# An opening with residual copies on VectorE and x loaded first, retention's transposes inside the gate's product, and the first branch tiles taken apart

## The chip, the core and the metric

One core of one Trainium2 chip runs the whole program. The time is device microseconds (us) of one execution. Engines are TensorE (PE), VectorE (DVE), ScalarE (ACT), GpSimd (POOL) and SyncE (SP), which issues all loads and stores.

## The reference

The input x has 1024 tokens of width 1024. What the change touches is the first block:

```python
mod = silu(c) @ w_ada + b_ada                 # six vectors: shift1, scale1, gate1, ...
h = rms_norm(x, g_pre_mix) * (1.0 + scale1) + shift1
xin, b_gate, c_gate, q, k, v, g = split(h @ w_in)
y_conv = short_conv_mixer(xin, b_gate, c_gate, conv_w)
y_ret = retention_mixer(q, k, v, g, positions) # 4 heads of 128, rotary q and k,
                                               # per-head norm, then silu(g) * o
mix = concatenate([y_conv, y_ret]) @ w_out
x = x + gate1 * rms_norm(mix, g_post_mix)
h = rms_norm(x, g_pre_mlp) * (1.0 + scale2) + shift2
x = x + gate2 * rms_norm(square(relu(h @ w_fc1)) @ w_fc2, g_post_mlp)
```

A second block follows (sparse attention with a selection of 256 keys, latent attention, gates, an MLP, a final norm). The change leaves it as it is, but for a bias table and two small constants of it that are prepared in the opening.

## The kernel before, in words

Activations stand in SBUF transposed: 8 chunks of 128 channels by 1024 tokens. Each product is done with operands split in a high and a low part (H and L for activations, WHI and WLO for weights), so a tile of 128 output channels takes, for each of 8 chunks k, three terms by two halves of 512 tokens: 48 matmuls (product, line 897). The matmuls of 512 columns follow each other at some 0.227 us. Output tiles are numbered w; tile w uses PSUM bank pair 0 or 4, and weight buffers w % 2.

**Weights.** SP loads tile w into RAW[w % 2] (load_w, line 599) once tile w - 2 is split. GpSimd splits tiles of the input projection (split, line 774): high part (line 780), then low part (782), after the product of tile w - 2 is done. For the output projection (w_out, tiles W_OUT0 = 28 and on) GpSimd splits only the first two; from the third on ScalarE makes the high part (high_part, line 1562) and GpSimd the low (low_part, line 790).

**Opening.** SP issues in this order: the identity, small constants, two vector tables; a mask constant (tri), the positions spread over 128 partitions (512 KB, ROT_S), the bias table TAB, the matrix REP; x in four pairs of blocks; two weight tiles; 16 tiles of w_ada (ADA_FIRST, m = 0 to 15, 512 KB each), of which m = 12 to 15 wait for a buffer; then decay tables, and the store of transposed x to a scratch (waits for all eight copies, s_xc). PE transposes x block by block into two PSUM pairs (block_transposed, 937). ScalarE squares block b and then copies transposed block b - 1 to X (lines 1503 to 1512), takes the root (1514), and VectorE makes the reciprocal, scales a block in place and adds one weighed w_ada tile (lines 1987 to 1994). PE then alternates the product of one odd w_ada tile with SILC (lines 952 to 958) with the transposes of one scaled block (964), which ScalarE copies to XN (1515 to 1517). After the modulations (2009 to 2012) ScalarE and VectorE write H and L chunk by chunk (1523, 2016 to 2025) and the first two tiles are computed side by side (opening_pair, 980). VectorE then reduces the rotary angles (2027 to 2033), ScalarE takes two sines (1526, 1527) and only then evicts tile 0 (line 1488), whose banks tile 2 needs.

**Retention.** Tiles come in groups q, k, v, g for each of four heads. After g's product ret_a (997) transposes v and the rotated k (16 transposes), waits for ScalarE's copy of the v tokens, and computes scores and block sums. ScalarE's order is: gate copy with Silu (1539), v tokens (1541), k tokens (1544). ret_b (1025) forms the head's output after the next q product, ret_c (1039) its sums of squares after k, spread (921) the inverse root after v; VectorE's ret_out (2068) then writes the head's chunk of Y. For the last head ret_b, ret_c and spread stand directly behind ret_a (1058 to 1060), with nothing between.

**Branch.** ScalarE copies Y's eight chunks to H, four before the last head's squares (1547, 1548), four after (1553 to 1556); VectorE makes L (low, 1940). Then come 16 half tiles of w_out (half_up, 1096, loop at 1130), 24 matmuls each, eight for each half of the tokens. SP loads four of their weight tiles; behind the fourth it waits for the last head's Y, issues the 4 MB reload of x (line 636) and then the other tiles (637). Each branch tile's squares are added up on VectorE, which waits for the reloaded x first (2258).

Of the kernel before, what the change touches and what calls it, by code (L numbers as in the profile page):

```python
# [138 lines left out]
def build(nc, x, positions, w_ada, w_in, w_out, w_fc1, w_fc2, positions_2, w_in_2, w_uq_2, w_ukv_2,  # L139
          w_branch_a_2, w_branch_b_2, w_out_2, w_ff1_2, w_ff2_2, rel_bias_2, vec, const, out):  # L140
    ctx = ExitStack()
    with ctx:
# [88 lines left out]
        FT = region("FT", K0 + 10240, S)  # L231

# [346 lines left out]
        def _(sp):  # L579
# [4 lines left out]
            tri = CONST_AT["tri"][0]  # L584
            sp.dma_start(STG[:, 2 * P:3 * P], const[:, tri:tri + P]).then_inc(s_const, 16)
            sp.dma_start(ROT_S[:, :].bitcast(I32), positions.partition_broadcast(P)).then_inc(s_rot, 16)
            sp.dma_start(TAB[0:BUCKETS, :], rel_bias_2).then_inc(s_tab, 16)
            c = CONST_AT["rep"][0]
            sp.dma_start(REP[:, :], const[:, c:c + P]).then_inc(s_tab, 16)
# [14 lines left out]
            for w in range(2):  # L604
                load_w(w, w_tile(w_in, 0, KC, W_IN[w][2], P), KC, P)
            for m in range(2 * KC):
                k = m // 2
                if m >= 12 and m % 2 == 0:
                    sp.wait_ge(s_msum, k - 5)
                elif m >= 12:  # L610
                    sp.wait_ge(s_scale, k - 5)
                c = D * ADA_GROUPS[1 - m % 2]
                sp.dma_start(ADA_FIRST[m % 12][:, :], w_ada[k * P:(k + 1) * P, c:c + D]).then_inc(s_ada_first[m % 12], 16)
            decay = CONST_AT["decay"][0]
# [158 lines left out]
        def _(pool):  # L773
# [13 lines left out]
            for w in range(W_OUT0 + 2):  # L787
                split(w % 2, w, w // 2 + 1, free=w >= 2)

            def low_part(w):  # L790

                pool.wait_ge(s_whi, w + 1)
                nc.gpsimd.tensor_sub(WLO[w % 2][:, :], RAW[w % 2][:, :], WHI[w % 2][:, :].bitcast(F32)).then_inc(s_w, 1)  # L793

# [15 lines left out]
            for w in range(W_OUT0 + 2, M1.w + 2):  # L810
# [80 lines left out]
        def _(pe):  # L891
# [38 lines left out]
            pe.wait_ge(s_const, 80)  # L930
            transpose(bank(7)[:, 0:NVA], STG[0:NVA, 0:P], NVA)
            transpose(bank(7)[:, NVA:NVA + NVB], STG[0:NVB, P:2 * P], NVB).then_inc(s_vt, 1)

            pe.wait_ge(s_tab, 32)
            mm(bank(6)[:, 0:8], REP[0:BUCKETS, :], TAB[0:BUCKETS, :], start=True, stop=True).then_inc(s_tp, 1)
# [15 lines left out]
            pe.wait_ge(s_dlt, 1)  # L951
# [27 lines left out]

            def opening_pair():  # L980
# [15 lines left out]

            def ret_a(h):

                pe.wait_ge(*reads(12 + 4 * h + 2))
                if h:  # L1000
                    pe.wait_ge(s_r_og, h)
                for t in range(NB):
                    last = transpose(bank(2, 2)[:, t * P:(t + 1) * P], R_VT[:, t * P:(t + 1) * P])
# [1686 lines left out]
```

## Time and profile before

| | us |
|---|---|
| median of 3 runs (lowest, highest) | 2899.28 (2897.71, 2907.05) |
| the profiled execution: its own time | 2898.13 |
| the profiled execution: its span | 2896.1 |
| PE busy | 2805.3 (97%) |
| VectorE busy | 1472.4 (51%) |
| GpSimd busy | 1031.9 (36%) |
| ScalarE busy | 742.9 (26%) |

Busy shares are of the whole span; a stage is read in the timeline, where each line gives start, duration, engine, source line, operation, what it writes and reads, how many instructions are merged, and in brackets how long the engine was idle before and what ended that. PEld is PE's weight load, SPq is SP's queue of DMA issues. The mean granted clock of PE was 0.991 of full speed.

### The profile page before, as it was taken

What the parts mean: (1) busy time and instruction counts of PE and PEld (TensorE: products, weight loads), DVE (VectorE), ACT (ScalarE), POOL (GpSimd) and SP (SyncE); (2) the same over time, 40 slices, a digit from 0 to 9 for tenths busy, and PEclk for the clock granted to TensorE, in tenths of its full rate; (3) what the DMA queues carried; (4) which work ended last, traced back from release to release, by engine and by line L of the source; (5) the groups of instructions that cost most, each with busy time, mean ns of one, the idle gap of its engine ahead of it and who ended that gap; (6) DMA issues with size and microseconds to landing.
All of it is one profiled execution on the core that took longest, in us unless ns stands there. A gap on an engine that the chain in (4) does not pass through costs nothing.

```text
span 2896.1 us, 36058 instructions
## 1 busy us (share of the span) xinstructions
PE 2805.3 (97%) x14772; PEld 2249.0 (78%) x14772; DVE 1472.4 (51%) x1829; ACT 742.9 (26%) x1094; POOL 1031.9 (36%) x451
## 2 busy tenths in 40 slices
PE   7999999999999999999999999899999999999998
PEld 4888888778888887776888466577887888888887
DVE  4853234652333334556999544996555423333324
ACT  5001124432111013454121456663111100011101
POOL 1433323454444444442132014001344434444434
PEclk9999999999999999999999999999999999999999
DMA  8531114223111123253132100002411111111112
GB/s 309 187 111 37 37 37 138 88 88 94 49 46 51 44 65 95 88 155 74 44 106 95 37 1 2 2 2 95 148 56 44 44 51 51 43 51 51 43 58 102
DMA packets 256235, 211.33 MB, mean 73 GB/s; under 512 B 23131, under 2 KB 240746, under 8 KB 255722
## 3 DMA queue, kind: packets, MB, share of 16 engines
q1 hardware_dynamic: 253082, 201.12, 22.6%
q10 hardware_dynamic: 3024, 8.39, 0.8%
q8 instruction: 93, 1.52, 0.2%
q14 instruction: 36, 0.29, 0.0%
HBM read 187.46 MB, written 20.97 MB: 72 GB/s over the span
## 4 chain that ended last, share of the span: by engine, by line
PE 79%; DVE 14%; ACT 3%; issue 2%; POOL 0%; DMA 0%; SPq 0%; ACTq 0%; DVEq 0%; POOLq 0%
PE PS L1161 18%; PE PS L1171 17%; PE PS L911 13%; PE PS L1107 9%; DVE MB L2439 6%; PE PS L1123 5%; PE PS L1408 3%; PE PS L895 3%; PE PS L1315 2%; PE PS L1373 2%; PE PS L1450 1%; DVE STEP L2543 1%; PE PS L1346 1%; DVE NMX L2577 1%; PE PS L1226 1%
## 5 line engine op out<-in xcount | busy, mean ns | idle before, releaser
L780 POOL TENSOR_TENSOR WHI<-RAW,ZERO 128x1024 fp32r<-128x1024 f32 x148 | 283.1, 1913 | 1160.6 <-PE PS L1161 284.9
L793 POOL TENSOR_TENSOR WLO<-RAW,WHI 128x1024 fp32r<-128x1024 f32 x112 | 270.1, 2412 | 476.6 <-ACT WHI L1566 476.6
L782 POOL TENSOR_TENSOR WLO<-RAW,WHI 128x1024 fp32r<-128x1024 f32 x148 | 406.8, 2749 | 11.6
L1680 ACT ACTIVATE RL<-PS 128x1024 f32<-128x1024 f32 x48 | 49.3, 1027 | 870.8 <-PE PS L1161 870.8
L911 PE MATMUL PS<-H,WHI 128*128 128x512 f32 x864 | 269.8, 394 | 2.4 <-DVE L L2592 0.9
L911 PE MATMUL PS<-L,WHI 128*128 128x512 f32 x864 | 267.3, 391 | 0.0
L911 PE MATMUL PS<-H,WLO 128*128 128x512 f32 x864 | 266.8, 390 | 0.0
L2354 DVE TENSOR_TENSOR FT<-RL 128x1024 f32<-128x1024 f32 x48 | 92.8, 1934 | 316.9 <-ACT RL L1680 316.9
L1566 ACT ACTIVATE WHI<-RAW 128x1024 fp32r<-128x1024 f32 x112 | 118.8, 1061 | 465.0 <-PE PS L1107 195.4
L1107 PE MATMUL PS<-H,WHI 128*128 128x512 f32 x512 | 202.1, 395 | 3.4 <-POOL WLO L793 1.9
L1107 PE MATMUL PS<-H,WLO 128*128 128x512 f32 x512 | 199.4, 390 | 0.0
L1107 PE MATMUL PS<-L,WHI 128*128 128x512 f32 x512 | 199.3, 389 | 0.0
L911 PEld LDWEIGHTS PS<-H,WHI 128*128 128x128 f32 x864 | 160.7, 189 | 38.2 <-issue 2.4
L911 PEld LDWEIGHTS PS<-L,WHI 128*128 128x128 f32 x864 | 162.7, 188 | 34.4
L911 PEld LDWEIGHTS PS<-H,WLO 128*128 128x128 f32 x864 | 162.7, 188 | 34.4
L2439 DVE TENSOR_SCALAR_CACHE_REDUCE MB<-SCO,CAND 128x384 bf16<-128x384 f32 (+2 forms) x198 | 174.3, 943 | 1.2
L2370 DVE TENSOR_TENSOR F2SUM<-F2SUM,PS 128x2048 f32<-128x2048 f32 x28 | 64.1, 2288 | 200.2 <-PE PS L1171 200.2
L1161 PE MATMUL PS<-A2H,WHI 128*128 128x512 f32 x512 | 157.8, 389 | 1.4 <-issue 1.4
L1161 PE MATMUL PS<-A2L,WHI 128*128 128x512 f32 x512 | 157.7, 389 | 0.0
L1161 PE MATMUL PS<-A2H,WLO 128*128 128x512 f32 x512 | 157.6, 389 | 0.0
L2577 DVE TENSOR_REDUCE NMX<-PS 128x1 f32<-128x128 f32 (+26 forms) x128 | 92.8, 725 | 123.8 <-PE PS L1318 110.1
L1171 PE MATMUL PS<-F2H,WHI 128*128 128x512 f32 x448 | 138.0, 389 | 1.3 <-ACT MS L1907 1.3
(375 smaller groups left out, 5487.1 us busy)
## 6 DMA issues: line engine op xcount, KB each, us to landing
RAW<-w_fc SPq DMA_DIRECT2D x96, 512.0 KB, 3.9
RAW<-w_ff SPq DMA_DIRECT2D x68, 512.0 KB, 3.6
RAW<-w_in SPq DMA_DIRECT2D x62, 512.0 KB, 3.9
ADA<-w_ada SPq DMA_DIRECT2D x32, 512.0 KB, 5.0
RAW<-w_out SPq DMA_DIRECT2D x24, 512.0 KB, 4.0
ADA_FIRST<-w_ada SPq DMA_DIRECT2D x16, 512.0 KB, 9.7
X<-x_scratch SPq DMA_DIRECT2D x2, 4096.0 KB, 12.2
GB<-gate_scratch SPq DMA_DIRECT2D x8, 1024.0 KB, 6.1
```

The costliest lines, as they stand in the source:

```text
L780: nc.gpsimd.tensor_add(WHI[j][:, 0:n], RAW[j][:, 0:n], ZERO[:, 0:1].to_broadcast([P, n])).then_inc(s_whi, 1)
L782: nc.gpsimd.tensor_sub(WLO[j][:, 0:n], RAW[j][:, 0:n], WHI[j][:, 0:n].bitcast(F32)).then_inc(s_w, 1)
L793: nc.gpsimd.tensor_sub(WLO[w % 2][:, :], RAW[w % 2][:, :], WHI[w % 2][:, :].bitcast(F32)).then_inc(s_w, 1)
L911: last = mm(bank(b + t), wt[:, k, :], half(a, (k + at) % KC, t), start=(k == 0 and n == 0), stop=(k == KC - 1 and n == 2))
L1107: last = mm(bank(w_bank(w)), wt[:, k, :], half(a, k, e), start=(k == 0 and n == 0), stop=(k == KC - 1 and n == 2))
L1123: last = mm(bank(w_bank(w) + c), wt[:, k, c * P:(c + 1) * P], half(a, k, e), start=(k == 0 and n == 0), stop=(k == 3 and n == 2))
L1161: last = mm(bank(b + t), wt[:, k, :], a[:, k * S + t * HALF:k * S + (t + 1) * HALF], start=(k == 0 and n == 0), stop=(k == KC - 1 and n == 2))
L1171: last = mm(bank(b + 2 * c + t), wt[:, k, c * P:(c + 1) * P], a[:, k * S + t * HALF:k * S + (t + 1) * HALF], start=(k == 0 and n == 0), st ...
L1566: A(WHI[w % 2][:, :], RAW[w % 2][:, :], ACT.Copy).then_inc(s_whi, 1)
L2354: V.tensor_tensor(FT[:, :], RL[i % 2][:, :], RL[i % 2][:, :], ALU.mult).then_inc(s_h32, 1)
L2439: V.tensor_scalar(mask(b), scores(b), CAND[:, b - 2:b - 1].bitcast(F32), 0.0, op, ALU.add, accum_out=REACH[:, b - 2:b - 1]).then_inc(s_dve, 1)
L2577: V.reduce_max(NMX[:, n % 2:n % 2 + 1], bank(2 * (n % 2), 2)[:, 0:w], AX, negate=True).then_inc(s_nm, 1)
```

## The change

Loading: five DMAs (tri, positions, TAB, REP and with them the semaphore counts) move from ahead of x to behind the w_ada tiles; the two weight tiles move between the w_ada tiles, ahead of m = 6 and m = 10. x's transposed blocks are copied to X by VectorE. ScalarE does squares alone, has a root of a constant ahead of them, and makes the high parts of the two first weight tiles. The bias product stands behind the modulation products, and VectorE's copies of its result and of two constants stand ahead of the angle reduction. In each head the 16 transposes are issued inside g's product, ahead of its chunks 3 and 5, and ScalarE copies the tokens before the gate. Behind the last head, the first two branch tiles (j = 0, 1) are issued in pieces around ret_b, ret_c and spread; terms 0 and 2 use H, term 1 uses L. The third branch tile is split by GpSimd into buffers WHIX and WLOX of its own. The diff, without blank and most unchanged lines, and dedented by eight:

```diff
@@ -229,6 +229,8 @@
+WHIX = region("WHIX", K0 + 8192, S, F32R)
+WLOX = region("WLOX", K0 + 10240, S, F32R)
@@ -581,12 +583,6 @@
-    tri = CONST_AT["tri"][0]
-    sp.dma_start(STG[:, 2 * P:3 * P], const[:, tri:tri + P]).then_inc(s_const, 16)
-    sp.dma_start(ROT_S[:, :].bitcast(I32), positions.partition_broadcast(P)).then_inc(s_rot, 16)
-    sp.dma_start(TAB[0:BUCKETS, :], rel_bias_2).then_inc(s_tab, 16)
-    c = CONST_AT["rep"][0]
-    sp.dma_start(REP[:, :], const[:, c:c + P]).then_inc(s_tab, 16)
@@ -601,16 +597,23 @@
-    for w in range(2):
-        load_w(w, w_tile(w_in, 0, KC, W_IN[w][2], P), KC, P)
+        if m in (6, 10):
+            w = (m - 6) // 4
+            load_w(w, w_tile(w_in, 0, KC, W_IN[w][2], P), KC, P)
+    tri = CONST_AT["tri"][0]
+    sp.dma_start(STG[:, 2 * P:3 * P], const[:, tri:tri + P]).then_inc(s_tab, 16)
+    sp.dma_start(TAB[0:BUCKETS, :], rel_bias_2).then_inc(s_tab, 16)
+    c = CONST_AT["rep"][0]
+    sp.dma_start(REP[:, :], const[:, c:c + P]).then_inc(s_tab, 16)
+    sp.dma_start(ROT_S[:, :].bitcast(I32), positions.partition_broadcast(P)).then_inc(s_rot, 16)
@@ -784,13 +787,22 @@
-    for w in range(W_OUT0 + 2):
-        split(w % 2, w, w // 2 + 1, free=w >= 2)
+    for w in range(2):
+        low_part(w)
+    for w in range(2, W_OUT0 + 2):
+        split(w % 2, w, w // 2 + 1)
+    w = W_OUT0 + 2
+    pool.wait_ge(s_raw[w % 2], 16 * loads(w))
+    pool.wait_ge(s_mm, w - 2)
+    nc.gpsimd.tensor_add(WHIX[:, :], RAW[w % 2][:, :], ZERO[:, 0:1].to_broadcast([P, S])).then_inc(s_whi, 1)
+    pool.wait_ge(s_whi, w + 1)
+    nc.gpsimd.tensor_sub(WLOX[:, :], RAW[w % 2][:, :], WHIX[:, :].bitcast(F32)).then_inc(s_w, 1)
@@ -807,7 +819,7 @@
-    for w in range(W_OUT0 + 2, M1.w + 2):
+    for w in range(W_OUT0 + 3, M1.w + 2):
@@ -927,12 +939,9 @@
-    pe.wait_ge(s_const, 80)
+    pe.wait_ge(s_const, 64)
-    pe.wait_ge(s_tab, 32)
-    mm(bank(6)[:, 0:8], REP[0:BUCKETS, :], TAB[0:BUCKETS, :], start=True, stop=True).then_inc(s_tp, 1)
@@ -948,7 +957,6 @@
-    pe.wait_ge(s_dlt, 1)
@@ -977,6 +985,9 @@
+    pe.wait_ge(s_tab, 48)
+    mm(bank(7)[:, 0:8], REP[0:BUCKETS, :], TAB[0:BUCKETS, :], start=True, stop=True).then_inc(s_tp, 1)
@@ -994,22 +1005,27 @@
+    def ret_turned(h, k):
+        if k == 3:
+            pe.wait_ge(*reads(12 + 4 * h + 2))
+            if h:
+                pe.wait_ge(s_r_og, h)
+            for t in range(NB):
+                last = transpose(bank(2, 2)[:, t * P:(t + 1) * P], R_VT[:, t * P:(t + 1) * P])
+            last.then_inc(s_r_vT, 1)
+        if k == 5:
+            pe.wait_ge(s_r_k, h + 1)
+            if h:
+                pe.wait_ge(s_ret_y, h)
+            else:
+                pe.wait_ge(s_mod, 1)
+            for t in range(NB):
+                last = transpose(bank(6, 2)[:, t * P:(t + 1) * P], R_KR[:, t * P:(t + 1) * P])
+            last.then_inc(s_r_kT, 1)
-        pe.wait_ge(*reads(12 + 4 * h + 2))
...
-        last.then_inc(s_r_kT, 1)
@@ -1044,7 +1060,7 @@
-            product(w)
+            product(w, ready=(lambda k, h=h: ret_turned(h, k)) if kind == "g" else None)
@@ -1055,9 +1071,38 @@
+    def first_tiles(j, k, terms):
+        w = W_OUT0 + j
+        hi, lo = k_n(WHI[w % 2], KC, P), k_n(WLO[w % 2], KC, P)
+        if k == 0 and 0 in terms:
+            pe.wait_ge(s_w, w + 1)
+            pe.wait_ge(*reads(w - 2))
+        pe.wait_ge(s_hi, KC + k + 1)
+        if 1 in terms:
+            pe.wait_ge(s_lo, k + 1)
+        for n in terms:
+            wt, a = ((hi, H), (hi, L), (lo, H))[n]
+            last = mm(bank(w_bank(w)), wt[:, k, :], half(a, k, 0),
+                      start=(k == 0 and n == 0), stop=(k == KC - 1 and n == 2))
+        if k == KC - 1:
+            last.then_inc(s_mm, 1)
+    for k in range(3):
+        for j in range(2):
+            first_tiles(j, k, (0, 2))
     ret_b(RET_HEADS - 1)
+    for j in range(2):
+        first_tiles(j, 3, (0, 2))
     ret_c(RET_HEADS - 1)
+    for k in range(3):
+        for j in range(2):
+            first_tiles(j, k, (1,))
     spread(RET_HEADS, 6)
+    first_tiles(0, 3, (1,))
+    first_tiles(1, 3, (1,))
+    for j, k in ((0, 4), (0, 5), (0, 6), (1, 4), (1, 5), (0, 7), (1, 6), (1, 7)):
+        first_tiles(j, k, (0, 1, 2))
@@ -1097,7 +1142,8 @@
-        hi, lo = k_n(WHI[w % 2], KC, P), k_n(WLO[w % 2], KC, P)
+        hi, lo = (WHIX, WLOX) if w == W_OUT0 + 2 else (WHI[w % 2], WLO[w % 2])
+        hi, lo = k_n(hi, KC, P), k_n(lo, KC, P)
@@ -1127,9 +1173,8 @@
-    for h in range(16):
-        half_up(W_OUT0 + h, h // 8, (H, L), (lambda k: pe.wait_ge(s_lo, k + 1)) if h == 0 else None,
-                0 if h >= 8 else None, h - 8)
+    for h in range(2, 16):
+        half_up(W_OUT0 + h, h // 8, (H, L), None, 0 if h >= 8 else None, h - 8)
@@ -1496,25 +1541,27 @@
+    A(ACC[:, 0:1], ones, ACT.Sqrt, bias=eps, scale=1.0 / D)
-    for b in range(NB + 1):
...
-        if b:
-            act.wait_ge(s_xt, b)
-            block_copied(X, b - 1).then_inc(s_xc, 1)
+    for b in range(NB):
+        if b % 2 == 0:
+            act.wait_ge(s_x[b // 2], 16)
+        if b >= 2:
+            act.wait_ge(s_xsq, b - 1)
+        A(SQ[b % 2][:, :], XT[:, b * D:(b + 1) * D], ACT.Square, accum_out=SSQ[:, b:b + 1]).then_inc(s_xsq, 1)
     for b in range(NB):
         act.wait_ge(s_xnt, b + 1)
         block_copied(XN, b).then_inc(s_xnc, 1)
+        if b in (4, 6):
+            w = (b - 4) // 2
+            act.wait_ge(s_raw[w], 16)
+            A(WHI[w][:, :], RAW[w][:, :], ACT.Copy).then_inc(s_whi, 1)
@@ -1536,24 +1583,23 @@
-            copy_out(w, R_G[:, :], ACT.Silu)
...
             A(R_KTOK[:, :], bank(6, 2), ACT.Copy, scale=KDEC[:, h:h + 1]).then_inc(s_r_ktok, 1)
+            copy_out(w, R_G[:, :], ACT.Silu)
-                for k in range(4):
+                act.wait_ge(s_ret_y, RET_HEADS - 1)
+                for k in range(KC - 1):
-    for k in range(4, KC):
-        if k == KC - 1:
-            act.wait_ge(s_ret_y, RET_HEADS)
-        A(chunk(H, k), chunk(Y, k), ACT.Copy).then_inc(s_hi, 1)
+    act.wait_ge(s_ret_y, RET_HEADS)
+    A(chunk(H, KC - 1), chunk(Y, KC - 1), ACT.Copy).then_inc(s_hi, 1)
@@ -1634,11 +1680,11 @@
-    act.wait_ge(s_whi, W_OUT0 + 2)
+    act.wait_ge(s_whi, W_OUT0 + 3)
-        if i < 7:
+        if 0 < h and i < 7:
@@ -1950,11 +1996,10 @@
-    dve.wait_ge(s_tp, 1)
-    V.tensor_copy(DLT[:, :], bank(6)[:, 0:8]).then_inc(s_dlt, 1)
-    dve.wait_ge(s_const, 80)
-    link(V.tensor_copy(IDB[:, :], ident))
-    link(V.tensor_copy(TRB[:, :], STG[:, 2 * P:3 * P]))
+    for b in range(NB):
+        dve.wait_ge(s_xt, b + 1)
+        V.tensor_copy(X[:, :].rearrange("p (k s) -> p k s", k=KC)[:, :, b * P:(b + 1) * P],
+                      bank(2 * (b % 2), 2).rearrange("p (k s) -> p k s", k=KC)).then_inc(s_xc, 1)
@@ -2024,6 +2069,11 @@
+    dve.wait_ge(s_tp, 1)
+    V.tensor_copy(DLT[:, :], bank(7)[:, 0:8]).then_inc(s_dlt, 1)
+    dve.wait_ge(s_tab, 48)
+    link(V.tensor_copy(IDB[:, :], ident))
+    link(V.tensor_copy(TRB[:, :], STG[:, 2 * P:3 * P]))
```

## Rows read from the trace of the kernel before

**Rows 1.** Opening: SP's timeline; the issues of the first w_ada tiles (min/median/max ns).

```profile
2.79 0.43 SPq L586 DMA_DIRECT2D ROT_S<-positions  x1
4.20 2.47 SPq L591 DMA_DIRECT2D XT<-x  x4
L613 SPq DMA_DIRECT2D ADA_FIRST<-w_ada x16: 328/432/4314, 13.5 to 33.6; - x16
```

**Rows 2.** x's landing; rate in 1.5 us slices from 0; the last w_ada tile (33.6).

```profile
DMA to landing us min/median/max: 6.0/9.1/12.2
...
GB/s 0 79 178 273 297 410 415 421 423 407 407 313 289 345 412 410 401 415 415 407 410 407 412 410 407 410 399 544 478 393 371 524 459 393 117 265 382 415 379 312
...
ADA_FIRST<-w_ada SPq DMA_DIRECT2D x1, 512.0 KB, 9.2
```

**Rows 3.** Timeline of the opening, PE, ScalarE and VectorE.

```profile
10.21 6.39 PE L895 MATMUL PS<-IDN,XT 128*128 128x128 f32 x32 [2.00 <-DMA XT<-x]
...
25.92 1.28 ACT L1514 ACT_TABLE_LOAD   x1
...
27.86 1.15 DVE L1993 TENSOR_SCALAR XT<-XT,RS 128x1024 f32<-128x1024 f32 x1
...
29.06 1.70 PE L895 MATMUL PS<-IDN,XT 128*128 128x128 f32 x8 [3.03 <-DVE XT L1993]
...
48.71 1.88 PE L956 MATMUL PS<-ADA_FIRST,SILC 128*1 128x512 f32 x4
...
50.52 1.09 PE L895 MATMUL PS<-IDN,XT 128*128 128x128 f32 x8
```

**Rows 4.** VectorE's copies out of PSUM at line 2253 (min/median/max ns, first and last start).

```profile
L2253 DVE COPY Y<-PS x8: 1218/1225/1225, 561.2 to 669.0; 128x1024 f32<-128x1024 f32 x8
```

**Rows 5.** Timeline: a constant's cast in the opening, and the end of the angle reduction.

```profile
8.58 0.23 DVE L1957 CAST TRB<-STG 128x128 bf16<-128x128 f32 x1
...
77.84 2.38 POOL L780 TENSOR_TENSOR WHI<-RAW,ZERO 128x1024 fp32r<-128x1024 f32 x1 [49.39 <-PE PS L991]
...
78.50 2.27 DVE L2030 TENSOR_SCALAR CT<-CT 128x1024 f32<-128x1024 f32 x1
...
83.96 0.70 PE L911 MATMUL PS<-H,WHI 128*128 128x512 f32 x2 [0.82 <-ACT CX L1488]
```

**Rows 6.** Timeline: the scores' first matmuls of heads 0 and 1.

```profile
246.08 2.02 PE L1016 MATMUL PS<-R_QR,R_KR 128*128 128x128 f32 x16 [0.37 <-ACT R_VTOK L1541]
...
303.76 2.02 PE L1016 MATMUL PS<-R_QR,R_KR 128*128 128x128 f32 x16 [1.71 <-ACT R_VTOK L1541]
```

**Rows 7.** Timeline of the tail behind the last head.

```profile
417.78 2.35 POOL L782 TENSOR_TENSOR WLO<-RAW,WHI 128x1024 fp32r<-128x1024 f32 x1
...
424.87 4.62 DVE L1943 TENSOR_TENSOR L<-Y,H 128x1024 fp32r<-128x1024 f32 x4
...
425.06 0.94 PE L1032 MATMUL PS<-R_SD,R_VTOK 128*128 128x128 f32 x4 [2.36 <-issue]
...
430.31 1.02 ACT L1550 ACTIVATE R_SQ<-PS 128x1024 f32<-128x1024 f32 x1 [6.55 <-PE PS L1035]
...
438.02 1.21 DVE L2071 TENSOR_TENSOR Y<-R_OG,PS 128x1024 f32<-128x1024 f32 x1
...
441.64 0.50 PE L1107 MATMUL PS<-H,WHI 128*128 128x512 f32 x1 [0.86 <-DVE L L1943]
```

**Rows 8.** Landing of x's reload (issued 439.32) and of the next tile's weights (issued 446.42); a branch tile's split.

```profile
X<-x_scratch SPq DMA_DIRECT2D x1, 4096.0 KB, 12.4
...
RAW<-w_out SPq DMA_DIRECT2D x1, 512.0 KB, 6.9
...
442.86 1.06 ACT L1566 ACTIVATE WHI<-RAW 128x1024 fp32r<-128x1024 f32 x1 [2.53 <-PE PS L1107]
...
444.00 2.40 POOL L793 TENSOR_TENSOR WLO<-RAW,WHI 128x1024 fp32r<-128x1024 f32 x1 [23.87 <-ACT WHI L1566]
```

More of the change, by code:

```diff
@@ L994, in opening_pair @@
                         last.then_inc(s_mm, 1)
-            def ret_a(h):
-                pe.wait_ge(*reads(12 + 4 * h + 2))
[L1000 to L1003, printed above, removed]
-                last.then_inc(s_r_vT, 1)
-                pe.wait_ge(s_r_k, h + 1)
-                if h:
-                    pe.wait_ge(s_ret_y, h)
-                else:
-                    pe.wait_ge(s_mod, 1)
-                for t in range(NB):
-                    last = transpose(bank(6, 2)[:, t * P:(t + 1) * P], R_KR[:, t * P:(t + 1) * P])
-                last.then_inc(s_r_kT, 1)
+            def ret_turned(h, k):
[15 more added lines that the diff above has]
+                    last.then_inc(s_r_kT, 1)
+            def ret_a(h):
                 pe.wait_ge(s_r_q, h + 1)
@@ L1501, in block_copied @@
                          bank(2 * (b % 2), 2).rearrange("p (k s) -> p k s", k=KC), ACT.Copy)
-            for b in range(NB + 1):
-                if b < NB:
-                    if b % 2 == 0:
-                        act.wait_ge(s_x[b // 2], 16)
-                    if b >= 2:
-                        act.wait_ge(s_xsq, b - 1)
-                    A(SQ[b % 2][:, :], XT[:, b * D:(b + 1) * D], ACT.Square, accum_out=SSQ[:, b:b + 1]).then_inc(s_xsq, 1)
-                if b:
-                    act.wait_ge(s_xt, b)
-                    block_copied(X, b - 1).then_inc(s_xc, 1)
+            for b in range(NB):
[4 more added lines that the diff above has]
+                A(SQ[b % 2][:, :], XT[:, b * D:(b + 1) * D], ACT.Square, accum_out=SSQ[:, b:b + 1]).then_inc(s_xsq, 1)
             act.wait_ge(s_xsq, NB)
```

## The prediction

> **What bounds the kernel now.** The page's busy table says TensorE (PE) is busy 97% of the span, so an edit pays only where PE stands idle, or runs on the low clock. The timelines of three stretches show where that is.
>
> Opening, 0 to 59 us. SP issues the positions and other tables ahead of x, whose issue starts at 4.20 [rows 1]. The first x pair lands 6.0 us later, the last after 12.2, and the DMA rate stays near 410 GB/s from then on; the last modulation-weight tile (m = 15), issued at 33.6, lands 9.2 us later, at 42.8 [rows 1, 2]. Meanwhile ScalarE alternates squares and copies of x until 25.90, loads the root table (1.28) and lets VectorE scale block 0 at 27.86, so the second transposes begin at 29.06 after 3.03 idle. The eighth ones end at 51.6 [rows 3].
>
> Retention. In each head PE waits for ScalarE's token copy after the gate's product: 0.37 us in head 0, 1.71 in head 1 and the same in heads 2 and 3 [rows 6].
>
> Tail, 415 to 460. After 2.36 idle, PE forms the last head's output in 5.2 us, first on the low clock; squares, roots, gating and the split of the last chunk follow, and the first branch tile's last chunk starts at 441.64 [rows 7].
>
> **Opening, part by part.** Five table DMAs leave the way of x. Its issue moves from 4.20 to 2.40 (1.8 us), and 0.72 MB less lies ahead (1.8 us at the steady rate [rows 2]; the two overlap). I take 1.9: pairs at 8.3 to 16.0 (bounds 0.9 and 3.0). VectorE copies each block instead of ScalarE. No row has this copy; the nearest is a copy of the same size out of PSUM, 1.22 [rows 4]. PE's first four blocks take 1.55 each, being on the low clock [rows 3]. The last x pair, at 16.0, sets the end: block 6 is transposed by 18.0 and copied by 19.3, block 7, transposed beside that copy, is copied by 20.5. ScalarE's eight squares at 1.05 end at 18.2, and its root table is loaded while x is awaited, so the root is ready first. Reciprocal, scaling: transposes start near 21.6 instead of 29.06, and after 0.5 us idle, so on the full clock, which saves about 1.8 more. That would be 9.2.
>
> But the loads cap it. From the last x (17.9) to m = 15 (42.8) the same bytes flow at the full rate before and after: 24.9 us. From 16.0 this gives 40.9, plus the last product (1.88) and transposes (1.09) with its start: 43.9, against 51.6. **Gain 7.7** (bounds 6.2 and 9.2). The high parts of the two first tiles on ScalarE (two of 1.06) fit between transposed blocks, as it works 1.02 of 2.83 us there; GpSimd's two low parts (2.4 each) end by 46, before PE wants them near 51. The moved tables go out behind m = 15, land by about 45, and PE asks for them near 48: nothing, but all of the lateness if that 3 us cover goes. The bias product hides in PE's wait for the first split chunk.
>
> The third bias copy and two casts now stand ahead of the angle reduction: two casts of about 0.23 each and the copy, 0.6 in all [rows 5]. They delay the sines and ScalarE's eviction behind them, for which PE waits until 83.96 already. There is more: the clamp took 2.27 us while GpSimd split a tile from 77.84; moved 0.6 later, the chain meets more of that. **Loss 1.0** (0.5 to 3).
>
> The Trainium skill ("SBUF — State Buffer", the port sides) says that VectorE in a two-port mode or with two SBUF inputs and GpSimd take one port pair exclusively, for a whole instruction. By it, the third reduction step, with two SBUF inputs, could itself be shut out, and the loss be near 3.
>
> **Retention, heads 0 to 2.** The 16 transposes stay on PE, now inside the gate's product. ScalarE's two copies happen under it, and the gate's copy with its table load leaves the way: 0.37 + 1.71 + 1.71 = **3.8 gained**. All later matmuls now queue behind the transposes' waits inside the product: at its fourth chunk the value copy is 3 us old; at its sixth (7 us in) VectorE's previous output, begun 0.3 us into the product, is 5 us old. Lower bound 3.0, if a few tenths per head stay.
>
> **Tail.** Let t = 0 be the end of the last gate product with its transposes inside (417.4 before, where they stood behind it). Both kernels do 3.6 us of retention products; after, at once. Then twelve matmuls of 0.227 for two branch tiles, on chunks that ScalarE copies at about 1 us each from 1.3 on, all seven before the squares, which begin later than that at 10.7; the second tile's split ends at 4.65, because its high part waits for the gate product (417.78 + 2.35, counted from 415.5) [rows 7]. So PE waits 0.6, ends these at 7.0, and forms the head's output at full clock in 3.6 (5.2 before, and 2.36 idle before it). Squares at 10.7 to 11.7; sums to 13.7 under which k = 3 is placed; root, reciprocal 14.2; the spread, behind six matmuls, 15.0 to 16.8. On VectorE four low parts took 4.62; now GpSimd splits the third tile from 4.65 to 9, and two-input subtractions beside it stretch as the clamp did: 0.8 late at the gating. That puts gating at 18.5 to 19.7 and the last chunk's low part at 22.1; nine matmuls remain. Two tiles end at 24.2. Before, the first ended 0.7 after 441.64 and the second 5.45 later: 447.8, which is 30.4. **6.2** so far.
>
> What is late next: x's reload is issued once gating is done, at 19.7, and takes 12.4; tile 4's weights are issued right behind it. Where these were issued 7 us after x they landed 1.6 us after it [rows 8], in the order of issue. Now: 19.7 + 12.4 + 1.6 = 33.7, plus high part 1.06 and low part 2.40 and their starts: tile 4 can begin at 37.3. PE finishes tile 3 at 24.2 + 10.9 = 35.1. It waits 2.2 us, so the tail gives **4.0** (bounds 1.5, with the clock dropping as after the 2.36 idle, and 6.5). The third tile's own buffers only make sure that it is ready at 24.2.
>
> The Trainium skill ("DMA: Bandwidth & Descriptors", Queues, rings and completion order) says that the descriptors of one issuing row start in order on each DMA engine. By that rule tile 4's weights cannot overtake x; the landings agree [rows 8].
>
> **Sum.** 7.7 - 1.0 + 3.8 + 4.0 = 14.5. Against the profiled execution (2898.1, its span 2896.1) that is 2883.6; the runs' median is 1.2 above it, so I predict 2885 in its terms. PE bounds most of the rest, which moves as a block.
>
> **Rivals.**
> A. *Loads set both ends.* x comes only 0.9 sooner, the small-packet weight tiles in the middle of the stream cost 1.5, tile 4's weights come 3 us later than assumed. Gains 5.0 - 1.0 + 3.3 + 1.0 = 8.3: 2891. For it: the saturated rate. Against it: unchanged bytes.
> B. *Slower: the low clock in the opening.* PE now works in short bursts between x pairs and copies. If it keeps 1.2 GHz through the eight modulation steps, each costs about 1.9 more (seven of them 13.6), and if the opening pair of 96 matmuls also stays there, 17 more. Half of the time worked on the low clock is lost, so the 14.5 are eaten once it lasts 29 us longer than today; with all 30.6 lost the time is 2915. Against it: PE rose to full clock in the midst of x blocks with such gaps [rows 3], within 6.4 us.
> C. *Ports.* Page "SBUF — State Buffer" as above; told by rows, subtractions and reductions that meet GpSimd lose a whole GpSimd instruction (clamp 2.27). One more in the angle chain and one in the tail: 14.5 - 2 - 1 = 11.5, so 2888.
> D. *No wait at tile 4*, x's reload sharing the engines with the weights: 14.5 + 2.2 and 1.3 of stretch not met: 18, so 2881.
> That the change does nothing (table DMAs hidden anyway) is excluded by the 3.03 and 1.71 idles.
>
> **Numbers.** Forecast 0.60, A 0.11, B 0.04, C 0.13, D 0.12. Over 0.3% (8.7 us, about what a measurement can tell from no change): faster (forecast, C, D) 0.85; within: A, 0.11; slower: B, 0.04. The range of the forecast with C and D and most of A is 2879 to 2891.
>
> **What would show it.** Last transposes of the opening ending near 44; PE full clock in them; no PE wait before the retention scores; GpSimd's third split beside stretched low parts; one PE wait of about 2 us before the fifth branch tile. Wrong if PE waits for the tables, or if an opening at 44 is not still there at the third product, 7 us earlier than 83.96.

## The result, and the profile after

The kernel after takes 2893.61 us (median of 11 runs, 2888.44 to 2896.73); the kernel before, on the same chip, 2900.32 (11 runs, 2895.55 to 2907.05). The ratio is 0.9973, 95% interval 0.9965 to 0.9981: faster by some 0.27%, small but clear of the scatter: 6.7 us between the medians, 8.4 between the means (2900.67 and 2892.25). The forecast was 14.5 faster, and 2893.61 lies outside its range. The profiled execution of the kernel after took 2896.73, its span 2894.7: the slowest of its eleven, so it shows only 1.4 of the gain at its end. The stages have to be read one by one, and in the first 1100 us they can be.

**Opening.** The timeline of the opening in the kernel after (start, duration, engine, line, operation, idle before in brackets), which answers to [rows 3]:

```profile
9.49 1.23 DVE L2001 COPY X<-PS 128x1024 f32<-128x1024 f32 x1 [9.49 <-PE PS L907]
11.16 8.46 DVE L2001 COPY X<-PS 128x1024 f32<-128x1024 f32 x7 [0.45 <-PE PS L907]
...
20.57 1.09 PE L907 MATMUL PS<-IDN,XT 128*128 128x128 f32 x8 [0.41 <-DVE XT L2038]
...
35.45 1.88 PE L964 MATMUL PS<-ADA_FIRST,SILC 128*1 128x512 f32 x4 [1.40 <-DMA ADA_FIRST<-w_ada]
...
42.92 1.09 PE L907 MATMUL PS<-IDN,XT 128*128 128x128 f32 x8
...
51.35 1.19 PE L1002 MATMUL PS<-H,WHI 128*128 128x512 f32 x2 [3.16 <-DVE L L2070]
```

VectorE's copy takes 1.23, the second transposes begin at 20.57, on the full clock after 0.41 idle (29.06 and 3.03 before), and the last of them end at 44.01 (forecast 43.9). A modulation product, the sixth, waits 1.40 for its load (m = 11), which is PE's last wait for a load: from there the last three products follow each other 2.83 apart. The last tile, m = 15, lands at 40.7, and PE comes to it at 41.11. The opening pair's first matmul is at 51.35, where the kernel before has it at 58.95: 7.6 gained.

**Rotary chain.** VectorE, GpSimd and PE behind it, which answer to [rows 5], and below them the windows view of PE (busy and count, granted clock, DMA share, GB/s):

```profile
67.72 5.32 DVE L1997 SCALAR_TENSOR_TENSOR CT<-ROT_C,CT 128x1024 f32<-128x1024 f32 x3
...
69.94 2.01 POOL L783 TENSOR_TENSOR WHI<-RAW,ZERO 128x1024 fp32r<-128x1024 f32 x1 [24.32 <-PE PS L1002]
...
73.07 2.77 DVE L2080 TENSOR_SCALAR CT<-CT 128x1024 f32<-128x1024 f32 x1
...
79.02 1.01 PE L923 MATMUL PS<-H,WHI 128*128 128x512 f32 x2 [3.79 <-ACT CX L1533]
```

The chain of waits has the third of the three steps by itself:

```profile
70.23 2.81 DVE CT L1997
```

```profile
79.00:84.00 5.00, 4.98 (x15) 0.66 0.10 13
```

The three reduction steps take 5.32, where they took 3.75 before; the third one, begun 0.3 behind GpSimd's high part, takes 2.81 where the other two take 1.24. The clamp takes 2.77. The third product starts at 79.02 instead of 83.96, so 4.94 of the 7.6 are left. It starts after 3.79 idle and on the low clock: the chain of waits has its 144 matmuls at 34.48 us, and at 32.92 before. That leaves 3.38. Counted from the opening pair, the steps start 16.37 behind it, and 15.77 before the change: 0.60 later. GpSimd's high part starts 18.59 behind it, and 18.89 before: PE's clock rose a little sooner in the pair, so GpSimd came 0.3 earlier. Before the change the third step was 0.6 ahead of GpSimd.

**Retention.** The scores no longer wait. Heads 1 and 2 in the timeline, which answer to [rows 6]:

```profile
298.04 1.95 PE L1032 MATMUL PS<-R_QR,R_KR 128*128 128x128 f32 x16
...
353.84 1.95 PE L1032 MATMUL PS<-R_QR,R_KR 128*128 128x128 f32 x16
```

They are 55.80 apart; before, two heads were 57.66 apart (303.76 and 361.42). The q product of head 3 starts 7.66 earlier than before: 4.28 gained in three heads (forecast 3.8).

**Tail.** The last gate product ends at 409.65 (t = 0 of the forecast). The timeline, which answers to [rows 7, 8], then two stretches of PE's windows, then the landings:

```profile
414.36 0.50 PE L1086 MATMUL PS<-H,WHI 128*128 128x512 f32 x1 [0.74 <-POOL WLO L785]
...
415.33 7.46 DVE L1989 TENSOR_TENSOR L<-Y,H 128x1024 fp32r<-128x1024 f32 x4
...
416.24 3.21 POOL L805 TENSOR_TENSOR WLOX<-RAW,WHIX 128x1024 fp32r<-128x1024 f32 x1
...
420.31 1.03 ACT L1598 ACTIVATE R_SQ<-PS 128x1024 f32<-128x1024 f32 x1 [2.81 <-PE PS L1051]
...
425.24 2.97 PE L937 MATMUL PS<-IDN,RS 128*128 128x128 f32 x16
...
428.25 1.22 DVE L2121 TENSOR_TENSOR Y<-R_OG,PS 128x1024 f32<-128x1024 f32 x1 [0.85 <-PE PS L937]
...
434.34 0.47 PE L1153 MATMUL PS<-H,WHIX 128*128 128x512 f32 x1
...
448.38 0.80 PE L1153 MATMUL PS<-H,WHI 128*128 128x512 f32 x1 [2.87 <-POOL WLO L793]
```

```profile
420.00:430.00 10.00, 9.82 (x54) 0.83 0.00 0
...
440.00:450.00 10.00, 7.13 (x29) 0.89 0.46 131
```

```profile
X<-x_scratch SPq DMA_DIRECT2D x1, 4096.0 KB, 13.6
...
RAW<-w_out SPq DMA_DIRECT2D x1, 512.0 KB, 14.8
```

In the forecast's time: squares at 10.66 (10.7), gating from 18.6 to 19.8 (18.5 to 19.7), the two first tiles done at 24.7 (24.2). Then tile 4's weights, issued at 429.94, land at t = 35.1 (33.7), and tile 4 starts at 38.7 (37.3) after 2.87 idle. Its stretch of 117 matmuls, up to the chain sums, takes 28.15 in the chain of waits; on the full clock the same 117 take 26.82 (first experiment). PE was on the low clock once more, between 420 and 430 (0.83): the 16 transposes that spread the inverse roots take 2.97, and VectorE's gating waits 0.85 for them. The chain sums (line 1112) start at 476.52, and at 485.48 before: 8.96 in all, of which the tail gave 1.3.

Up to some 1110 us PE works through as before, and 9.1 of the gain are there. Behind that no step is changed, but this execution has more stretches of low clock: the granted clock is 0.98 between 1100 and 1300 where the kernel before has 1.00, 0.93 in 1600 to 1700 (0.97), 0.91 in 1800 to 1900 (0.95). The offset falls in the same stretches, to 5.7 by 1270 and, after a rise to 7.3, to 1.3 between 1620 and 1920, and then stays.

### The profile page after: what moved, and what is told of

Read it like the earlier page. It is cut to its first block, busy times and chain, and to the rows that moved or that the text cites. A ratio compares the mean times of both kernels' runs of the same rounds, so it can differ in the third digit from the quotient of the medians.

```text
span 2894.7 us, 36076 instructions
## 1 busy us (share of the span) xinstructions
PE 2812.7 (97%) x14772; PEld 2252.9 (78%) x14772; DVE 1483.8 (51%) x1837; ACT 737.4 (25%) x1088; POOL 1030.2 (36%) x450
## 4 chain that ended last, share of the span: by engine, by line
PE 79%; DVE 14%; ACT 2%; issue 2%; SPq 1%; DMA 1%; POOL 1%; ACTq 0%; DVEq 0%; POOLq 0%
PE PS L1206 18%; PE PS L1216 17%; PE PS L923 13%; PE PS L1153 9%; DVE MB L2489 6%; PE PS L1169 5%; PE PS L1453 3%; PE PS L907 3%; PE PS L1360 2%; PE PS L1418 2%; PE PS L1495 1%; DVE STEP L2593 1%; PE PS L1391 1%; DVE NMX L2627 1%; PE PS L1271 1%
## 5 line engine op out<-in xcount | busy, mean ns | idle before, releaser
L923 PE MATMUL PS<-H,WHI 128*128 128x512 f32 x864 | 271.1, 395 | 5.4 <-ACT CX L1533 3.8
L923 PE MATMUL PS<-L,WHI 128*128 128x512 f32 x864 | 267.6, 391 | 0.0
L923 PE MATMUL PS<-H,WLO 128*128 128x512 f32 x864 | 267.1, 390 | 0.0
L1153 PE MATMUL PS<-H,WHI 128*128 128x512 f32 x488 | 194.5, 399 | 5.4 <-POOL WLO L793 4.8
L1153 PE MATMUL PS<-H,WLO 128*128 128x512 f32 x488 | 191.5, 392 | 0.0
L1153 PE MATMUL PS<-L,WHI 128*128 128x512 f32 x488 | 191.5, 392 | 0.0
## 6 DMA issues: line engine op xcount, KB each, us to landing
X<-x_scratch SPq DMA_DIRECT2D x2, 4096.0 KB, 13.6
```

The costliest lines, as they stand in the source:

```text
L923: last = mm(bank(b + t), wt[:, k, :], half(a, (k + at) % KC, t), start=(k == 0 and n == 0), stop=(k == KC - 1 and n == 2))
L1153: last = mm(bank(w_bank(w)), wt[:, k, :], half(a, k, e), start=(k == 0 and n == 0), stop=(k == KC - 1 and n == 2))
```

## The experiments

**Casts and the bias copy.** Theory: the third reduction step, 0.6 late behind two casts and a copy, meets GpSimd's split.

```diff
+            dve.wait_ge(s_tab, 48)
+            link(V.tensor_copy(IDB[:, :], ident))
+            link(V.tensor_copy(TRB[:, :], STG[:, 2 * P:3 * P]))
...
-            V.tensor_copy(DLT[:, :], bank(7)[:, 0:8]).then_inc(s_dlt, 1)
-            dve.wait_ge(s_tab, 48)
-            link(V.tensor_copy(IDB[:, :], ident))
-            link(V.tensor_copy(TRB[:, :], STG[:, 2 * P:3 * P]))
```

The casts move ahead of the modulations, where VectorE is idle, and the bias copy behind the clamp.

> The two constant casts stand in VectorE's idle time ahead of the modulations and the bias copy behind the angle reduction; all else as in the changed kernel, whose third product starts at 79.02, 27.67 us after the opening pair. Port theory (the chain met GpSimd's split of the third tile because it was 0.5 us late, and the idle of 3.79 us lowered PE's clock): the third product starts 25.0 us after the pair as before the change, near 76.4, its first matmuls at 1.2 GHz at most briefly, and everything behind is 2.6 + 1.5 = 4.1 us earlier. Rival (only the added instructions count, and the rest is chance or the clock alone): 0.5 us earlier.

Its timeline around the clamp:

```profile
67.18 3.74 DVE L1997 SCALAR_TENSOR_TENSOR CT<-ROT_C,CT 128x1024 f32<-128x1024 f32 x3
...
70.96 2.27 DVE L2079 TENSOR_SCALAR CT<-CT 128x1024 f32<-128x1024 f32 x1
...
70.18 2.49 POOL L783 TENSOR_TENSOR WHI<-RAW,ZERO 128x1024 fp32r<-128x1024 f32 x1 [24.62 <-PE PS L1002]
...
76.41 0.70 PE L923 MATMUL PS<-H,WHI 128*128 128x512 f32 x2 [0.94 <-ACT CX L1533]
```

The chain of waits then has the third product at 32.92, as before the change. The steps start 0.54 earlier (0.60, counted from the opening pair), and now the third begins before GpSimd does, runs in its usual time, and it is GpSimd's instruction that is stretched (2.49 for 2.01). The third product starts at 76.41, 2.6 earlier, and stays on the full clock, 1.56 more: 4.2 lost behind these three small instructions. The median is 2888.89 (2886.59 to 2892.59, 7 runs), ratio 0.9966 (0.9951 to 0.9981). The chain sums start 6.5 earlier, at 470.0; some 2.3 of that is that this execution's tail kept the full clock, even behind 2.8 idle at tile 4:

```profile
420.00:430.00 10.00, 9.42 (x49) 1.00 0.52 200
...
440.00:450.00 10.00, 7.16 (x32) 1.00 0.35 106
```

**GpSimd waits for the reduction.** The other side of the same collision: the third split waits for the clamp.

```diff
+            pool.wait_ge(s_red, 1)
```

> The changed kernel, but GpSimd starts splitting the third tile only once the angle reduction is done. Port theory: the reduction runs as without GpSimd, its three steps 3.75 us and the clamp 0.7 instead of 5.32 and 2.77; the sines end near 74; the third product then waits for the split instead, and starts near 76 instead of 79.02. Rival (the longer steps have another cause, such as the DMA writes or PE): steps and clamp stay at 5.3 and 2.8, and the third product starts near 80 or later, as its split now begins after 75.9.

```profile
67.53 3.75 DVE L1998 SCALAR_TENSOR_TENSOR CT<-ROT_C,CT 128x1024 f32<-128x1024 f32 x3
...
71.31 0.69 DVE L2081 TENSOR_SCALAR CT<-CT 128x1024 f32<-128x1024 f32 x1
...
72.09 1.89 POOL L783 TENSOR_TENSOR WHI<-RAW,ZERO 128x1024 fp32r<-128x1024 f32 x1 [26.65 <-DVE CT L2081]
```

With the casts left where they are, the steps take 3.75, the clamp 0.69 instead of 2.77, and the third product starts at 76.5, now behind GpSimd's low part. The later split costs something further on: PE waits 0.62 for GpSimd in the same product, at 99.19, and the chain sums start at 473.42, 3.1 earlier than in the kernel after and not 4.1. One run: 2893.62. The casts themselves cost tenths; their price is the meeting with GpSimd.

**Weights ahead of x's second load.** SP issues five branch tiles' weights before the reload instead of four:

```diff
-            for i in range(4):
+            for i in range(5):
...
-            for h in range(4, 16):
+            for h in range(5, 16):
```

> The changed kernel, but the fifth branch tile's weights are issued ahead of x's reload. Queue theory (the fifth tile waits 2.87 us because its weights land behind 4 MB of x, and the clock falls in that idle): no wait before the fifth tile, which starts near 445.3 instead of 448.38, full clock behind, and the first chain sums near 472 instead of 476.5: 4.4 us gained. Rival (GpSimd or ScalarE is late anyway, or the sixth tile's weights, now behind x, take over the wait): under 1.5 us gained, with a wait of 2 to 3 us one tile later.

The chain of waits there has no wait left ahead of the fifth tile:

```profile
434.15 37.67 PE PS L1153 x165
471.82 0.79 PE PS L1112 x8
```

The chain sums come 4.7 earlier: 2.87 of wait, 1.3 of low clock, some tenths of starts. The last gate product ends within 0.2 of where it did, so from there to the chain sums it is 62.4, and 66.9 in the kernel after. Median 2885.2 (2884.64 to 2888.27, 5 runs), ratio 0.9950 (0.9933 to 0.9966). x's reload, now issued with one tile more ahead of it, is not missed. The ratio is 6.6 us better than that of the kernel after (0.9973), more than the 4.7 that the stage shows; the rest is scatter.

**PE kept at work in the third product's wait.** 24 transposes of the identity into a free bank stand in the wait.

```diff
+                    if w == 2:
+                        for _ in range(24):
+                            transpose(bank(2)[:, 0:P], ident)
```

> The changed kernel with 24 transposes of the identity into a free bank between the opening pair and the third product; no result uses them. Clock theory (3.79 us idle lowers the clock, which costs the third product 1.5 us): the third product starts at 79.0 as before but runs at 2.4 GHz throughout, 144 matmuls in 32.9 instead of 34.5 us, 1.5 us gained behind it. Rival (the slow matmuls behind the wait come from contention with VectorE and GpSimd): still 34.5 us.

```profile
76.44 2.79 PE L907 MATMUL PS<-IDN 128*128 128x128 f32 x24
78.98 0.71 PE L923 MATMUL PS<-H,WHI 128*128 128x512 f32 x2
```

The third product starts at 79.0 as before, but for another reason, so this run does not set the clock apart as it was meant to. Its opening pair starts at 51.99, 0.64 later, and GpSimd's split 19.31 behind the pair: now the third step is ahead of it, with the casts still in place, and is not stretched (PE was on the low clock for longer in this pair, and GpSimd waits for one of its tiles). ScalarE's eviction is over at 77.44, and what holds the product until 79.0 are the transposes themselves.

```profile
68.36 3.74 DVE L2000 SCALAR_TENSOR_TENSOR CT<-ROT_C,CT 128x1024 f32<-128x1024 f32 x3
...
71.30 2.55 POOL L783 TENSOR_TENSOR WHI<-RAW,ZERO 128x1024 fp32r<-128x1024 f32 x1 [25.60 <-PE PS L1002]
...
76.44 1.00 ACT L1536 ACTIVATE CX<-PS 128x1024 f32<-128x1024 f32 x1
```

Without them PE would have waited about 1 us and not 3.79. The 144 matmuls take 32.9, and the chain sums start at 475.1, 1.4 earlier. One run: 2892.13.

The twelve traces together (before, after and the ten runs of experiments) tell more than this one. In all six where GpSimd's high part began ahead of the third step (by 0.11 to 0.59), that step took 2.80 to 2.87 us; in all six where it began behind (by 0.35 or more), 1.22 to 1.23. And where PE waited 3.67 to 4.07 us ahead of the third product (six runs) its 144 matmuls took 34.33 to 34.53, where it waited 0.82 to 1.00 (three runs) 32.92 to 33.14, beside the same VectorE and GpSimd instructions. Every run agrees with the low clock coming from the long wait, but none fills that wait alone.

**The second input tile's weights last.** They are asked for behind m = 15 instead of m = 10.

```diff
-                if m in (6, 10):
-                    w = (m - 6) // 4
-                    load_w(w, w_tile(w_in, 0, KC, W_IN[w][2], P), KC, P)
+                if m == 6:
+                    load_w(0, w_tile(w_in, 0, KC, W_IN[0][2], P), KC, P)
...
+            load_w(1, w_tile(w_in, 0, KC, W_IN[1][2], P), KC, P)
```

ScalarE's high part of that tile moves behind its last opening step with it.

> The second input-projection tile's weights are asked for behind the last modulation tile (m = 15) instead of behind m = 10, so 0.5 MB less lies ahead of that modulation tile. Theory (the forecast's cap): the modulation products of the opening are paced by the loads, so 0.5 MB at the steady rate, about 1.3 us, comes off: the last second-transposes end near 41.6 (42.9 in the changed kernel) and the opening pair's first matmul starts near 50.0 (51.35). Rival: the pace is set by VectorE and ScalarE between the modulation steps, or the second tile's own split becomes late: start at 51.3 or later, with a PE wait for GpSimd's low part. In both the third product still waits for ScalarE's angle copy; by the theory it starts no earlier than 78, since the reduction chain there is tied to GpSimd's split and the casts ahead of it.

```profile
41.13 1.09 PE L907 MATMUL PS<-IDN,XT 128*128 128x128 f32 x8
...
50.69 1.19 PE L1002 MATMUL PS<-H,WHI 128*128 128x512 f32 x2 [2.95 <-DVE L L2071]
```

```profile
40.00:52.00 12.00, 8.72 (x48) 0.70 1.01 420
```

The last transposes come 1.8 earlier (1.3 expected): the loads do set them. The pair comes only 0.7 earlier (1.35 expected). PE's granted clock between 40 and 52 is 0.70, where it was 0.85 in the kernel after, and the 16 small products of line 985 alone take 3.08, where they took 1.94: that is the 1.1 that is missing. One run: 2892.98.

**The change's three parts, undone one by one.** First the branch tiles: no interleaving of the two first tiles with the last head, the third tile in the shared buffers, H copied as before. Its core:

```diff
-            for k in range(3):
-                for j in range(2):
-                    first_tiles(j, k, (0, 2))
...
-            for h in range(2, 16):
-                half_up(W_OUT0 + h, h // 8, (H, L), None, 0 if h >= 8 else None, h - 8)
+            for h in range(16):
+                half_up(W_OUT0 + h, h // 8, (H, L), (lambda k: pe.wait_ge(s_lo, k + 1)) if h == 0 else None, 0 if h >= 8 else None, h - 8)
```

> The changed kernel with its branch-tile part alone undone (first two tiles not interleaved ahead of the last head's output, third tile in the shared buffers, chunks of H copied as before); opening and transposes stay changed. Theory (the branch-tile part came to nothing, because tile 4 waits for weights that land later, and PE falls to the low clock after that wait): opening pair 51.35, third product 79.0, last gate product ends near 409.7, and the chain sums start near 476.0 to 477, where the changed kernel has 476.5, so the time is within 1 us of it in this stretch; the 1.3 gained in the tail were head 3's wait for the token copy (1.71). Rival (the forecast's sum): the branch-tile part is worth 4.0 less that 1.7, so undoing it costs 2.3: chain sums near 478.8. A second rival: the transposes in the gate's product cost the tail something that the branch-tile part hides: chain sums past 480.

In this execution the opening pair is at 53.0, 1.7 later than in the kernel after, from a low clock in the opening; the last gate product ends at 411.15 and the chain sums start at 479.14. From the one to the other are 68.0, and 66.9 in the kernel after: the branch part is worth 1.1, against 2.3 by the forecast (its 4.0 less head 3's 1.7). Both stretches hold low clock, though (0.87 of full speed from 410 to 450 here, 0.93 in the kernel after); the first experiment, whose tail kept the full clock, has 64.6, 3.4 less than this run. One run: 2887.43. The same kernel was then timed in six runs:

> The changed kernel with its branch-tile part alone undone, as in the earlier run, now timed in five rounds, because past 1060 us executions of one kernel differ by more than the part in dispute. Theory (the branch-tile part is worth nothing on balance): median within 3 of the changed kernel's 2893.6, and below it is as likely as above. Rival (the forecast's sum, worth 2.3 or more): median of 2895 or more. In the profile the last gate product ends about 60 us after the third one's start plus the same distances as in the changed kernel, and the chain sums start 66.4 to 67.7 after it (66.8 in the changed kernel).

Median 2888.81 (2882.97 to 2893.14, 6 runs), ratio 0.9955 (0.9942 to 0.9968), beside 0.9973 (0.9965 to 0.9981) with the part in place: no gain from it can be measured, rather the contrary. The 68.0 stand again (409.58 to 477.55). Its two profiled executions show what blurs all totals here. The chain of waits of the first and of the second:

```profile
429.79 49.35 PE PS L1116 x213
479.14 0.79 PE PS L1076 x8
```

```profile
428.17 49.38 PE PS L1116 x213
477.55 0.79 PE PS L1076 x8
```

And PE's windows behind 1590 us, again of the first and the second:

```profile
1590.00:1680.00 90.00, 82.12 (x426) 0.98 0.10 28
1800.00:1880.00 80.00, 67.47 (x885) 0.94 0.01 2
```

```profile
1590.00:1680.00 90.00, 82.17 (x382) 0.92 0.08 23
1800.00:1880.00 80.00, 69.20 (x847) 0.88 0.01 2
```

The second is 1.6 ahead at the chain sums and stays so until 1635 us; then it is 2.9 behind by 1686 and 5.4 behind by 1889, in the stretches where its clock is lower, and so its span ends 5.4 longer (2890.8 and 2885.4): one program, and 7 us between two executions.

Then retention: transposes behind the gate's product, and ScalarE's gate copy first again.

```diff
-                    product(w, ready=(lambda k, h=h: ret_turned(h, k)) if kind == "g" else None)
+                    product(w)
...
+                    copy_out(w, R_G[:, :], ACT.Silu)
...
-                    copy_out(w, R_G[:, :], ACT.Silu)
```

> The changed kernel with the retention part alone undone: the 16 transposes of each head stand behind the gate's product again, and ScalarE copies the gate ahead of the tokens and values. Theory: the waits for the token copy come back (about 0.4 in head 0, 1.7 in each later one), so the q products of heads 1, 2 and 3 start near 246.3, 304.0 and 361.6 (245.7, 301.6 and 357.4 in the changed kernel), and the chain sums start near 482 (476.5 plus 4.3 plus 1.7 of head 3). Rival: the transposes inside the product had a price of their own there (waits of PE in the product), so that less than 4.3 comes back by head 3.

```profile
300.19 2.02 PE L1027 MATMUL PS<-R_QR,R_KR 128*128 128x128 f32 x16 [1.71 <-ACT R_VTOK L1583]
...
357.86 2.02 PE L1027 MATMUL PS<-R_QR,R_KR 128*128 128x128 f32 x16 [1.71 <-ACT R_VTOK L1583]
```

Heads are 57.67 apart again, and the q product of head 3 starts at 361.44, 4.1 later than in the kernel after, though its third product started 0.2 earlier: the 4.3 of the three heads. Head 3's own 1.71 does not come on top. PE then no longer waits 0.74 for GpSimd's split, and tile 4 starts at 452.29, only 3.9 later. The chain sums start at 481.85, 5.3 later, because the 117 matmuls ahead of them take 29.56 here, 1.4 more than in the kernel after, on the low clock. One run: 2895.23.

Last the opening as before the change, with the other two parts in:

> The kernel before with the retention part and the branch-tile part of the change, and the opening left as it was. Theory: opening pair at 58.95 and third product at 83.96 as before (the stretched third reduction step comes from the opening's order alone: reduction of three 3.75, third step about 1.25, clamp 2.27), the q products of heads 1 to 3 gain 0.4, 2.2 and 4.2 or so, and the chain sums start near 480 (485.5 less 4.3 less 1.3). Rival: the third product's low clock and wait come from the retention part or from the turned order of splits; then the product starts later than 84, or its 144 matmuls take more than 33 us.

The pair is at 59.6, the reduction takes 3.74 again and the clamp 2.27, and the third product starts at 84.58 after 1.07. Heads are 55.81 apart. The chain sums start at 483.11, later than the 480 expected: 0.6 from the opening, 0.6 from one product's wait for GpSimd's low part, and tile 4's stretch on the low clock.

```profile
453.43 29.67 PE PS L1153 x117
```

So the wait at tile 4 and the clock behind it come with the branch part, whatever the opening does. One run: 2898.18.

**The three gains together** (casts early, weights first, second tile last; the edits as above):

> Three edits together on the changed kernel: the two table casts ahead of the angle reduction's wait (as the first run), five branch tiles' weights asked for ahead of x's second load (as the third run), and the second input tile's weights asked for behind the last modulation tile (as the run with it alone). If the three lost terms are separate, they add: opening pair near 50.0, third product near 75 to 76.4 with little wait, no wait before the fifth branch tile, chain sums near 466 (476.5 less 2.6 and 1.6 in the opening, 4.7 in the tail, 1.3 of the second tile), and a median near 2880 (2877 to 2884). Rival: past 1060 us the granted clock gives back what the opening and the tail gained, as in the profiled run of the changed kernel: chain sums near 466 all the same, but a median of 2885 to 2888.

```profile
75.97 33.14 PE PS L923 x144
```

The chain sums start at 466.68, 9.8 earlier than in the kernel after and 18.8 earlier than before. That is near the 466 expected, but not term by term: the last gate product ends 4.4 earlier (4.2 in the first experiment alone, so the second tile's weights added some 0.2 and not 1.3), and the tail gives 5.4, 0.9 more than with the weights alone, as it kept the full clock again. The wait and the collision are separate and add; the second tile's weights bring next to nothing. The median is 2884.95 (2880.77 to 2886.04, 5 runs), ratio 0.9942 (0.9929 to 0.9956), 17.2 under its own kernel before (2902.16) and outside the 2877 to 2884 expected, at the edge of the rival's range. The weights alone have 0.9950 (0.9933 to 0.9966): the best two versions measured, and not told apart by the runs.

## Why the prediction was right or wrong

**Opening, 7.7: right,** 7.6. The last transposes end 0.1 from where it put them, m = 15 lands at 40.7 (forecast 40.9), and half a megabyte less on the way moved the transposes by 1.8, so the loads do set the pace. One detail differs: the load that PE waited for last was m = 11, and behind it PE's own steps set the end, 0.4 behind the landing of m = 15. VectorE's copy was bounded from a copy of 1.22 and takes 1.23. The bias product and tables cost nothing, as forecast.

**Rotary chain, 1.0: wrong, the term that failed most.** It came to 4.2, within neither 1.0 nor its bounds (0.5 to 3). The delay behind "two casts of about 0.23 each and the copy, 0.6 in all" was right, 0.60 from the opening pair. The step at fault is the next one, "moved 0.6 later, the chain meets more of that", which the sum prices at 0.4. The third reduction step fell behind the start of GpSimd's high part and was held for its length: about 1.6; the clamp then met the low part, 2.77 for 2.27, 0.5; with the delay 2.7. The margin had been only 0.6 before the change, the size of the delay, and GpSimd came 0.3 earlier besides, which the forecast left out; in one run of the seven with the casts in place and GpSimd free to start, the pair's clock rose late enough for the step to stay ahead. The other 1.56 are a low clock after 3.79 idle, which the forecast took for a wait only, though it read the same thing in the tail, after 2.36 idle. The Trainium skill ("SBUF — State Buffer", SBUF: two separate sides) says that whichever starts first, a VectorE instruction in a two-port mode or with two SBUF inputs or a GpSimd one, holds the shared port pair for its whole length. By that rule the loss was to be near 3 before the clock; the trace agrees: GpSimd began at 69.94 and the third step at 70.23, and it ended at 73.04; where the step began first (69.70 against 70.18), GpSimd was the one stretched (2.49). Rival C had the mechanism and was given 0.13 only.

**Retention, 3.8: right in kind, low by 0.5** (4.28): the start behind each wait went with it, 1.86 a head instead of 1.71, and head 0 gave 0.54 instead of 0.37.

**Tail, 4.0: wrong in size;** it gave 1.3, under its lower bound of 1.5. The gating came within 0.1 of its forecast, but by luck. The forecast has it late by VectorE's stretched low parts; they took 7.46 and not 4.62, and still VectorE was ready first and waited 0.85 for PE's transposes, which ran on a low clock that the value leaves out. On the full clock (first experiment) the gating starts 17.7 behind the gate product, and not 18.5. The end of the two tiles was 0.5 late. What was mis-sized is the return of the weights: "19.7 + 12.4 + 1.6 = 33.7", where the reload took 13.6 and the weights came at 35.1. Tile 4 so waited 2.87 and not 2.2, and the low clock behind it took another 1.3, which the lower bound had and the value did not. 1.4 and 1.3 make the 2.7 missed. And 1.7 of the 4.0 were head 3's token wait, of which nothing reached tile 4 (it starts 3.9 later without the retention part, less than the 4.3 of the other heads), since PE's wait for GpSimd's split and a low clock (0.93 from 410 to 450, 1.00 without the part) stand in its place. The branch part itself, counted at 2.3, is worth 1.1 at the chain sums and nothing measurable in the total, as long as tile 4's weights are late. With these asked for first, the stretch from the gate product to the chain sums is 62.4, 5.6 under the 68.0 without the branch part, which had no wait at tile 4 to lose. The rival without a wait at tile 4 (D) is what a different order of two loads gives, not what this change does.

**The sum:** 7.6, less 4.2, plus 4.28 and 1.3, is 9.0 at the chain sums (14.5 forecast). The means of eleven runs each differ by 8.4, so that is about what arrives; the medians differ by 6.7. So 5.5 of the distance from 2885 to 2893.6 are the terms above; 1.0 is that the kernel before came out at 2900.3 here, not 2899.3; the remaining 2 are scatter, 8.3 us wide over the eleven runs of the kernel after. It goes with the granted clock, but not strictly: the four runs at 0.991 took 2888.98 to 2889.42, the four at 0.988 2893.61 and more, and of three at 0.989 two took 2893.70 and 2894.92, but one was the fastest of all, 2888.44. Why the clock falls in some executions behind 1100 us stays open. It is also open why the tail of the first experiment kept the full clock after the same idle.

**Rivals A, B:** A's 8.3 is near the 9.0 and its 2891 is the nearest price to the measured time, but by luck: the loads bear on both ends, as it says, yet the opening gave 7.6 and not 5.0, and the loss was in the rotary chain, where A has the forecast's 1.0; the opening's modulation steps did not keep the low clock (B).

## What to carry to other kernels

When small instructions are put ahead of a chain that another engine's work runs into, price the collision and not only the delay: list what GpSimd has in flight where each VectorE instruction with two SBUF inputs will start, and let the chain go first; a margin of tenths is none, as it moved by up to 1.0 with PE's clock from run to run. A freed stretch has to be followed to the next load: ask for the weights that are needed next ahead of a transfer of 4 MB that is needed later, without which the interleaving here gave 1.1 us, and with it 5.6. Count an idle of PE of 3 us as the idle and, at worst, up to 2.8 of low clock behind it (29.67 against 26.82), and read changes of under 0.3% stage by stage, as runs of one program differ by as much.

## What the hardware showed

- A clamp of 0.69 us takes 2.27 or 2.77 beside GpSimd's split; a reduction step of 1.25 takes 2.81; four low parts of 1.16 take 7.46 together. 0.54 us of shift decides which engine pays, and in all twelve traces the step is stretched only where it starts second.
- The same 117 matmuls take 26.82 or 28.15 to 29.67 after nearly the same idle (2.8 to 3.1), and the same 144 take 32.92 to 33.14 after 0.82 to 1.00 idle, 34.33 to 34.53 after 3.67 to 4.07.
- Two executions of one program differ by 7 us, all of it between 1635 and 1890 us, where their granted clocks differ.
